# Expert weights of a mixture-of-experts layer multiplied unsplit in fp32, with 64 of TensorE's columns for each half of a slab's columns, and twelve slab slots

## The diff under test

Every expert slab is multiplied unsplit in fp32; ring, splitting, the sum of halves and the low part of the activations are gone. The stationary operand is 64 columns (the tokens). For each 128 rows, two matmuls follow each other: columns 0 to 511 of the slab into partitions 0 to 63 of one PSUM bank, columns 512 to 1023 into partitions 64 to 127 of the same bank. Units take turns at the two banks of `pt`. Each of an expert's 12 slabs has a slot of its own; six of the new ones lie where the mixers' split parts were, and they are first loaded as the mixers' last slabs are done with. A slot is loaded again when both halves' matmuls of its slab are done. The gather adds high and low part in PSUM (256 columns instead of 512), and the combining matmuls take 64 rows each instead of 128.

```diff
-SLOTS = 6
-NATIVES = (0, 4, 8)
-SPLITS = [s for s in range(SLABS) if s not in NATIVES]
...
-LOADS = (1, 2, 0, 3, 5, 6, 4, 7, 9, 10, 8, 11)
-DEEP = 4
...
+        slots = [raw[:, RAW, :, :], raw[:, LAST[0], :, :], gate_s[:, :, :].rearrange("p t (k n) -> p (t k) n", n=N),
+                 raw[:, LAST[1], :, :], raw[:, LAST[2], :, :]]
+        slots += [freed[:, RING * part + q, :, :] for q in LAST for part in range(2)] + [w(H2, 2048, 4)]
...
+            def first_free(s):
+
+                if s == 0:
+                    sp.wait_ge(turn_out, TURNS[("z", G - 1)] + 2)
+                elif s == 2:
+                    sp.wait_ge(mixed_ready, 2)
+                elif s in (1, 3, 4):
+                    sp.wait_ge(lo_ready, MIXER_SLABS - RAW + 1 + (1, 3, 4).index(s))
+                elif s < 11:
+                    sp.wait_ge(slab_used, MIXER_SLABS - RAW + 1 + (s - 5) // 2)
+                else:
+                    sp.wait_ge(turn_out, len(TURN_SPLIT))
+                    sp.wait_ge(h2_split, NT)
+
+            def expert(i, j, e, first=False):
+
+                for s in range(SLABS):
+                    if first:
+                        first_free(s)
                     else:
-                        sp.wait_ge(lo_ready, low_through(i, j, held))
...
+                        for b in range(2):
+                            sp.wait_ge(tile_done[b], done_through(i, j - 1, s))
+                    sp.dma_start(in_rows[s], expert_slab_source(e, s)).then_inc(slot_in[s], 16)
...
                 for part in range(2):
                     for t in range(NT):
-                        mm = pe.matmul(dst[:, GROUP * ROWS * part:GROUP * ROWS * (part + 1)],
-                                       h2s[part][:, t, P * c:P * (c + 1)],
-                                       p_tr[:, buf, t, :, :].rearrange("p e r -> p (e r)"),
-                                       start=t == 0, stop=t == NT - 1)
+                        mm = pe.matmul(dst, h2s[part][:, t, P * c:P * (c + 1)], p_tr[:, buf, t, :, :].rearrange("p e r -> p (e r)"),
+                                       start=part == 0 and t == 0, stop=part == 1 and t == NT - 1)
...
+                    for part in range(2):
+                        for b in range(2):
+                            rows = slice(ROWS * b, ROWS * (b + 1))
+                            mm = pe.matmul(pu[:, 2 * t + b, :], p_rt[rows, (j - 1) % 2, P * t:P * (t + 1)],
+                                           d_parts[rows, part, 0:N], start=False, stop=True, skip_group_check=True)
...
-                            if is_native(s):
-                                mm = pe.matmul(pt[:, b, :], operand[:, k, :].bitcast(F32), in_rows[slot_of(s)][:, kk, N * b:N * (b + 1)],
-                                               start=opens, stop=last and kk == 1)
-                            else:
-                                q = ring_of(j, s)
-                                for part, ring in enumerate((ring_hi, ring_lo)):
-                                    mm = pe.matmul(pt[:, b, :], operand[:, k, :], ring[q].rearrange("p a n -> p (a n)")[:, cols],
-                                                   start=opens and part == 0, stop=last and kk == 1 and part == 1)
...
+                def slab(s, operand):
+
+                    bank = (j + s // 4) % 2
+                    pe.wait_ge(slot_in[s], loads_of(i, j, s))
+                    for kk in range(2):
+                        k = 2 * (s % 4) + kk
+                        for b in range(2):
+                            mm = pe.matmul(pt[ROWS * b:ROWS * (b + 1), bank, :], operand[:, k, :], in_rows[s][:, kk, N * b:N * (b + 1)],
+                                           start=s == 8 and kk == 0, stop=s % 4 == 3 and kk == 1, skip_group_check=True)
+                            if kk == 1:
+                                mm.then_inc(tile_done[b], 1)
...
-                def hi_part(to, s):
-                    act.wait_ge(slot_in[slot_of(s)], loads_of(i, to, s))
-                    act.wait_ge(slab_used, used_through(i, to, ring_before(to, s)))
-                    act.activation(ring_hi[ring_of(to, s)], slots[slot_of(s)], ACT.Copy).then_inc(hi_ready, 1)
...
+                def down_hi():
+
+                    act.wait_ge(grow_ready, i * TURNED + (j + 1))
+                    for b in range(2):
+                        act.wait_ge(combined[b], i * (NT * TURNED) + NT * (j + 1))
+                        act.wait_ge(tile_done[b], done_through(i, j, SLABS - 1))
+                    act.activation(d_parts[:, 0, 0:N], pt[:, j % 2, :], ACT.Identity,
+                                   bias=zero[:, 0:1], scale=g_row[:, j % 2:j % 2 + 1]).then_inc(d_hi, 1)
...
-                def lo_part(to, s):
-                    dve.wait_ge(hi_ready, split_through(i, to, s))
-                    q = ring_of(to, s)
-                    dve.tensor_tensor(ring_lo[q], slots[slot_of(s)], ring_hi[q], ALU.subtract).then_inc(lo_ready, 1)
-
-                def summing(u, b):
-                    dve.wait_ge(half_ready, i * (4 * TURNED) + (4 * j + 2 * u + b + 1))
-                    at = slice(ROWS * b, ROWS * (b + 1))
-                    dve.tensor_tensor(summed[at, :], pt[at, b, :], other_half[at, :], ALU.add).then_inc(sum_read, 1)
```

More of the change, by code:

```diff
@@ L82 @@
 MIXER_SLABS = FIRST_SLAB[-1] + 2
+LAST = [g % RAW for g in range(MIXER_SLABS - RAW, MIXER_SLABS)]
+RAW_SLOTS = {LAST[0]: 1, LAST[1]: 3, LAST[2]: 4}
 LAST_WOS = FIRST_SLAB[INDEX[("wos", 0)]] + 6
@@ L120 @@
 _turns("h2", 4, True)
[L123 to L153, removed]
 QT, KT, VV, QN, SQ, PROBS, PT, LN1 = 0, 2048, 4096, 6144, 7168, 8192, 9728, 4096
@@ L258, in decoder_layer @@
         pb = ctx.enter_context(nc.psum_tensor("pb", [P, N], F32))
-        slot_in = [sem(f"slot_in{i}") for i in range(SLOTS)]
-        raw_in = slot_in[:RAW]
+        slot_in = [sem(f"slot_in{i}") for i in range(SLABS)]
+        raw_in = [slot_in[RAW_SLOTS[q]] for q in range(RAW)]
         x_in = [sem(f"x_in{t}") for t in range(NT)]
@@ L276, in decoder_layer @@
         slab_used = sem("slab_used")
+        tile_done = [sem(f"tile_done{b}") for b in range(2)]
         consts = sem("consts")
@@ L373, in decoder_layer @@
         at_out = sem("at_out")
[L374 to L378, removed]
+        act_turned = sem("act_turned")
         d_hi = sem("d_hi")
         d_lo = sem("d_lo")
-        combined = sem("combined")
+        combined = [sem(f"combined{b}") for b in range(2)]
         final = sem("final")
@@ L422, in decoder_layer, with done_through @@
         narrow_t = dtb[0:64, 0:4, :].rearrange("p a b -> p (a b)")
-        slots = [raw[:, q, :, :] for q in range(RAW + 1)] + [gate_s[:, :, :].rearrange("p t (k n) -> p (t k) n", n=N), w(H2, 2048, 4)]
+        slots = [raw[:, RAW, :, :], raw[:, LAST[0], :, :], gate_s[:, :, :].rearrange("p t (k n) -> p (t k) n", n=N),
+                 raw[:, LAST[1], :, :], raw[:, LAST[2], :, :]]
+        slots += [freed[:, RING * part + q, :, :] for q in LAST for part in range(2)] + [w(H2, 2048, 4)]
         in_rows = [a.rearrange("p (k u) n -> p k (u n)", k=2) for a in slots]
         def loads_of(i, j, s):
[L430 to L449, removed]
+            before = sum(len(range(q, MIXER_SLABS, RAW)) for q in range(RAW) if RAW_SLOTS[q] == s)
+            return i * (16 * TURNED) + 16 * (before + j + 1)
+        def done_through(i, j, s):
+            return i * (TURNED * SLABS) + (j * SLABS + s + 1)
         slot = sb("slot", [P, NT, TABLE])
         gate = sb("gate", [P, NT, TABLE])
-        esel = sb("esel", [64, TABLE])
+        esel = sb("esel", [P, TABLE])
         count = sb("count", [P, EXPERTS])
@@ L478, in _ @@
                     g += 1
[L480 to L487, removed]
-                    else:
-                        sp.wait_ge(lo_ready, low_through(i, j, held))
[L490 to L501, removed]
+            def first_free(s):
[14 more added lines that the diff above has]
+                        first_free(s)
+                    else:
+                        for b in range(2):
+                            sp.wait_ge(tile_done[b], done_through(i, j - 1, s))
+                    sp.dma_start(in_rows[s], expert_slab_source(e, s)).then_inc(slot_in[s], 16)
             for e in range(EXPERTS):
-                expert(*divmod(e, TURNED), e)
+                expert(*divmod(e, TURNED), e, e == 0)
             sp.wait_ge(tables, 2)
@@ L605, in _ @@
             pool.dma_start(br_row[:, :], b_router.partition_broadcast(P).rearrange("p a d -> p (a d)")).then_inc(route_in, 16)
-            pool.memset(b_gu[2 * EXPERTS:P, :].bitcast(F32), 0.0).then_inc(cleared, 1)
-            for i in range(2):
-                pool.dma_start(work[32 * i:32 * i + 32, BRAW:BRAW + 2048], b_gate_up[0]).then_inc(bias_in, 16)
+            halves = b_gate_up[0].rearrange("e (u b n) -> b e u n", u=2, b=2)
+            for i in range(4):
```

(142 more changed lines are left out.)

197 lines of the change are left out of this document (51 added, 146 removed).

## What the kernel has to compute

```python
def moe_ffn(h, w_router, b_router, w_gate_up, b_gate_up, w_down, b_down):
    # h: (256, 1024); w_gate_up: (32, 1024, 2048); w_down: (32, 1024, 1024)
    logits = jnp.matmul(h, w_router) + b_router
    top_vals, top_idx = lax.top_k(logits, 4)
    gates = jax.nn.softmax(top_vals, axis=-1)
...
    def expert_block(args):
        xblk, e = args
        gu = jnp.matmul(xblk, w_gate_up[e]) + b_gate_up[e]
        g = jnp.minimum(gu[:, 0::2], 7.0)
        u = jnp.clip(gu[:, 1::2], -7.0, 7.0)
        act = (u + 1.0) * (g * jax.nn.sigmoid(1.702 * g))
        return jnp.matmul(act, w_down[e]) + b_down[e]
    # each token receives the sum of its four experts' rows, each times its gate
```

## The kernel as it stood

| | |
|---|---|
| time, median of 3 | 1526.23 us |
| profiled execution: its time / its span | 1525.65 us / 1523.9 us |
| PE, DVE, ACT, POOL busy | 96%, 79%, 68%, 13% of the span |
| granted TensorE clock, mean | 0.989 |
| first expert's first matmul | 463 us |
| DMA | 470.38 MB, mean 309 GB/s |
| a 1 MB slab of the experts, issue to landing | 8.7 to 11.5 us (medians of the groups) |
| a 1 MB slab of `w_in` in the mixer | 5.1 us |
| waits of SyncE's queue for a slot, expert loads | over 900 us in all |

### Its profile

The page is one execution under the profiler, slowest core; times in us unless marked ns, Lnnn a source line. Parts: engine busy times, 40 slices in busy tenths (PEclk is TensorE's granted clock), DMA queues, the critical chain, the costliest instruction groups (busy, mean ns, idle before and its releaser), DMA issues.

```text
span 1523.9 us, 17344 instructions
## 1 busy us (share of the span) xinstructions
PE 1470.5 (96%) x6721; PEld 1074.2 (70%) x6721; DVE 1201.9 (79%) x1246; ACT 1028.8 (68%) x1068; POOL 194.1 (13%) x102
## 2 busy tenths in 40 slices
PE   5999999999969999999999999999999999999997
PEld 4877799888756676667666767666767666666665
DVE  4767577777668888888888888888888888888886
ACT  4655566365446777777777777777777777777774
POOL 2000001221201111111112111112111112111111
PEclk9999999999979999999999999999999999999998
DMA  8443354343548999999999999999999999999994
GB/s 256 166 140 123 114 185 177 121 164 101 182 165 295 375 394 386 386 388 383 373 382 389 390 395 384 370 382 392 388 386 388 376 379 386 387 389 381 377 373 178
DMA packets 136521, 470.38 MB, mean 309 GB/s; under 512 B 7540, under 2 KB 7616, under 8 KB 136368
## 3 DMA queue, kind: packets, MB, share of 16 engines
q1 hardware_dynamic: 134736, 464.02, 81.8%
q0 software_dynamic: 1696, 5.17, 1.3%
HBM read 468.12 MB, written 1.05 MB: 308 GB/s over the span
## 4 chain that ended last, share of the span: by engine, by line
PE 79%; DMA 9%; DVE 7%; ACT 3%; issue 2%; POOL 1%; DVEq 0%; SPq 0%; ACTq 0%
PE pt L1015 27%; PE pt L1010 17%; PE pu L646 15%; DMA work<-in_w_gate_up 7%; PE pu L684 5%; PE pu L986 3%; PE pt L1028 2%; DVE w_lo L1906 2%; PE pb L956 2%; DMA work<-in_w_down 1%; PE pt L710 1%; PE pb L1049 1%; PE pa L1041 1%; DVE deep_lo L1906 1%; ACT w_hi L1388 1%
## 5 line engine op out<-in xcount | busy, mean ns | idle before, releaser
L1906 DVE TENSOR_TENSOR w_lo<-raw,w_hi 128x2048 fp32r<-128x2048 f32 x142 | 323.3, 2285 | 52.3 <-ACT w_hi L1388 52.2
L1388 ACT ACTIVATE w_hi<-raw 128x2048 fp32r<-128x2048 f32 x142 | 269.8, 1911 | 42.4 <-DMA raw<-in_w_gate_up 29.7
L1015 PE MATMUL pt<-w_hi,part_b 128*128 128x512 f32 x576 | 246.7, 428 | 0.0
L1010 PE MATMUL pt<-raw,part_b 128*128 128x512 f32 x512 | 240.4, 592 | 0.0
L1015 PE MATMUL pt<-w_lo,part_b 128*128 128x512 f32 x576 | 225.4, 391 | 0.0
L625 POOL TENSOR_TENSOR w_lo<-work,w_hi 128x2048 fp32r<-128x2048 f32 x24 | 109.7, 4571 | 705.7 <-ACT w_hi L1388 705.7
L646 PE MATMUL pu<-w_hi,part_a 128*128 128x512 f32 x512 | 169.7, 404 | 7.3 <-DVE w_lo L1504 5.4
L1504 DVE TENSOR_TENSOR w_lo<-raw,w_hi 128x2048 fp32r<-128x2048 f32 x56 | 128.7, 2317 | 49.0 <-ACT w_hi L1133 49.0
L1010 PEld LDWEIGHTS pt<-raw,part_b 128*128 128x128 f32 x512 | 96.8, 189 | 82.2 <-issue 76.7
L1911 DVE TENSOR_TENSOR summed<-pt,other_half 64x512 f32<-64x512 f32 x128 | 88.2, 689 | 65.7 <-ACT other_half L1398 64.4
L1015 PEld LDWEIGHTS pt<-w_lo,part_b 128*128 128x128 f32 x576 | 108.4, 188 | 31.5 <-issue 11.5
(11 more groups left out here) (304 smaller groups left out, 2658.1 us busy)
## 6 DMA issues: line engine op xcount, KB each, us to landing
raw<-in_w_gate_up SPq DMA_DIRECT2D x192, 1024.0 KB, 10.1
raw<-in_w_down SPq DMA_DIRECT2D x64, 1024.0 KB, 11.4
raw<-in_w_in SPq DMA_DIRECT2D x40, 1024.0 KB, 5.1
gate_s<-in_w_gate_up SPq DMA_DIRECT2D x32, 1024.0 KB, 10.1
work<-in_w_gate_up SPq DMA_DIRECT2D x32, 1024.0 KB, 11.5
gate_s<-in_w_down SPq DMA_DIRECT2D x32, 1024.0 KB, 11.3
work<-in_w_down SPq DMA_DIRECT2D x32, 1024.0 KB, 8.7
raw<-in_w_o_ssd SPq DMA_DIRECT2D x8, 1024.0 KB, 5.1
```

The lines of the kernel that those rows point to most:

```text
L1010: mm = pe.matmul(pt[:, b, :], operand[:, k, :].bitcast(F32), in_rows[slot_of(s)][:, kk, N * b:N * (b + 1)], start=opens, stop=last and kk ...
L1015: mm = pe.matmul(pt[:, b, :], operand[:, k, :], ring[q].rearrange("p a n -> p (a n)")[:, cols], start=opens and part == 0, stop=last and k ...
L1388: act.activation(ring_hi[ring_of(to, s)], slots[slot_of(s)], ACT.Copy).then_inc(hi_ready, 1)
L1906: dve.tensor_tensor(ring_lo[q], slots[slot_of(s)], ring_hi[q], ALU.subtract).then_inc(lo_ready, 1)
```

## A guess before measuring

Loading alone was taken to bound the experts: 390 MB from 465 us at 390 GB/s take 1000 us, ending at 1465; about 12 us behind the last slab and 2 us between span and time make 1479 us, range 1430 to 1502.

## Measured

Change in run time: -5.7%.

The changed kernel takes 1440.03 us (median, 1438.96 to 1442.87) beside 1526.86 us of the kernel before (four runs of each): ratio 0.9431, 95% interval 0.9411 to 0.9452, so 87 us or 5.7% faster. The prediction was 1479 us in a range of 1430 to 1502.

A forecast was written before the change was run, and what follows sets the result against it.

The forecast's parts named there:

- the halves overlap: Experts' matmuls: two matmuls using different column halves run side by side, a slab costs about 1.8 us, an expert some 26 us.
- loads would then set the pace: Experts after the change: TensorE falls behind the DMA engines as a limit, and loading alone sets the pace.
- What rate they have: Expert loads after the change: 390 GB/s taken, between 384 and 412, as twelve slots keep more loads waiting.
- The 390 MB that it counted from 465 us on: Expert loads: the other 372 of 384 slabs, taking 1000 us at 390 GB/s and ending at 1465 us.
- the sum would have come out: Whole kernel: loads end at 1465 us, about 12 us follow, 2 us between span and time, 1479 us in all.
- two limits stood side by side: Experts before: TensorE busy 397 of 400 us, about 32.4 us an expert; DMA at 384 GB/s, 32.8 us for twelve slabs.
- its optimistic end: Expert loads: at 412 GB/s, the best stretch, the 390 MB would need 947 us.
- taking the splits away is beside the path: Experts: the change takes the splits from ScalarE and VectorE, which are off the path; no size given.
- The slots: Start of the experts: twelve slabs, not eight, are in or under way at 465 us.
- The end: Behind the last slab: its matmuls, two passes for down rows, combining, the sum and the store, about 12 us.

## Afterwards

### Why the prediction was right in direction and in its main mechanism, and 39 us too high

**Main cause.** The kernel became 87 us faster because TensorE's work for an expert fell from 32.5 to 26.2 us (each measured with half the bytes loaded, where TensorE is hardly ever short of data), so that it stopped setting the pace; the loads took over, with 12.58 MB for an expert at 409 GB/s, 30.8 us. The fall to 26.2 us rests on the two halves of the columns working side by side: with both matmuls of a block sent to the same half a slab took 3.48 us instead of 1.77, and the kernel 1967 us. That the loads then ran at 409 GB/s rests on the splits being gone too: the kernel before, with the splits kept and 8 us less of matmuls for an expert, stayed at 379 GB/s and 1541 us. Of the 87 us, 59 are the pace of the experts, 22 the head start of slabs loaded ahead of them, and 5.5 lie outside the experts.

**That the halves overlap: right.** The prediction read it from four small fp32 matmuls that took 0.49 us instead of 0.92, and forecast 1.8 us for a slab and 26 us for an expert; measured 1.77 and 26.2. The Trainium skill, "TensorEngine Tiling (Array Packing)", section Theoretical Speedup, gives up to 2x for a dimension of at most 64. The traces agree: 3.48 over 1.77 is 1.97, for long fp32 matmuls too.

**That loads would then set the pace: right.** With only half of each slab loaded the changed kernel took 1309 us.

**What rate they have: the step that failed.** The prediction took 390 GB/s, a little above the mean of 384 that the experts had before, as it held the DMA engines to be at their limit there. It went up to 390 because twelve slots keep more loads waiting, and that reason was wrong too: the changed kernel with six slots instead of twelve also ran at 409 GB/s. The 390 MB that it counted from 465 us on take 1000 us at 390 GB/s and 954 us at the measured 409: 46 us less, and the sum would have come out at 1433 us, 7 us below the measured time. About 4.5 us of those 7 are the last loads, in which the rate falls off. Windows view of the kernel after (columns: stretch, length, busy PE, PEld, DVE, ACT, POOL, granted clock, DMA share, GB/s):

```profile
1410.00:1415.00 5.00, 4.75 (x24) 1.71 (x22) 0.00 (x0) 0.61 (x2) 0.00 (x0) 1.00 1.03 410
1415.00:1418.00 3.00, 2.98 (x16) 1.22 (x14) 1.16 (x4) 0.84 (x3) 0.00 (x0) 1.00 0.82 333
1418.00:1420.00 2.00, 1.55 (x8) 0.37 (x6) 0.85 (x2) 0.00 (x0) 0.00 (x0) 1.00 0.62 248
1420.00:1422.00 2.00, 2.00 (x12) 0.57 (x8) 0.00 (x0) 0.00 (x0) 0.00 (x0) 1.00 0.51 211
1422.00:1424.00 2.00, 2.00 (x14) 0.98 (x16) 0.00 (x0) 0.39 (x1) 0.00 (x0) 1.00 0.27 104
```

From 1415 to the last slab's arrival at 1424.7 some 2.1 MB were moved, 5.2 us' worth at 409 GB/s. One more us is that the profiled execution was the faster one, 1438.97 beside the median of 1440.03.

**That before the change two limits stood side by side: wrong in part.** The prediction had TensorE and the DMA engines both at their limit, the latter at 384 GB/s. With only half of each slab loaded the kernel before took 1516 us instead of 1527: the loads cost at most 0.7%. The DMA engines' busy share of 1.01 did not mean that 384 GB/s was all they could do: within one expert it was 1.03 at 412 GB/s and 0.97 at 343. The rate over 20 us windows, 412 at best, was in the prediction as its optimistic end and was the number to use: 409 came out. The Trainium skill, "DMA: Bandwidth & Descriptors", section Bandwidth, gives 341 GB/s for a single 1 MB transfer and 425 for 16 MB, one core loading; the 409 of 1 MB loads queued behind each other lies between them, and it lies above the about 358 GB/s that the same section has as each core's share when both cores of a memory stream, where here one core ran.

**That taking the splits away is beside the path: too simple.** The prediction called the splits on ScalarE and VectorE off the path. TensorE's saving alone would not have been enough: the kernel before without the matmuls of the low parts, 8 us less of TensorE work for an expert with all splits kept, took 1541 us, no less than before; with only half of each slab loaded as well it took 1410. There a load came so late that its split, and the sum of halves behind it, stopped TensorE for 3.7 us in each expert. With a slot that is free as soon as its slab is multiplied, even six slots keep the loads at 409 GB/s (1456 us). Idle copies and subtractions, as many as the splits on ScalarE and VectorE, cost the changed kernel nothing (1442 us), so it is not their traffic. The exact way in which the late slots lower the rate is not settled.

**The slots.** Twelve instead of six are worth 16 us (1456 against 1440 us), about what six slabs more at the start come to (15.4 us). The prediction, which counted twelve slabs in or under way at 465 us instead of eight, had this right in kind.

**The end: right.** The prediction took 12 us from the last slab's arrival to the end; TensorE began on that slab at 1424.8 and the span ends at 1437.2, 12.4 us.

### What to carry to other kernels

When a change takes the work off the engine that sets the pace, price what takes over by the best rate that it shows in short windows, not by its mean and not by its busy share: the mean of the kernel before, 384 GB/s, hid stretches at 412. This holds where the change also gives the buffers back early, as here; with the splits kept, less work for TensorE left the rate at 379. Loading half the bytes, with the same instructions, tells in one run which side sets the pace. When at most 64 rows are multiplied by wide weights, feed each half of TensorE's columns its own part of the weights: an unsplit fp32 slab took 1.77 us here and a split one 1.84 us (eight one-pass matmuls of 0.23 us), and splitting, its ring and its hold on the slots go away together.

### What the runs showed of the hardware that was not expected

- Queued loads of 1 MB reached 409 GB/s with 13.2 us from issue to landing (six slots) and with 18.5 us (twelve): more loads under way only lengthened each one's time.
- Near its top the DMA engines' busy share hardly follows the rate: 0.97 at 343 GB/s, 1.01 at 384, 1.03 at 409. With half of each slab loaded it was 0.58 at 194 and 0.73 at 241.
- 17 us of copies and 18 us of subtractions for an expert, all in SBUF, did not slow loads at 409 GB/s.
- Removing 8 us of TensorE work for an expert did not make the kernel faster (1541 against 1528 us): in the wait that it opened the granted clock fell, to 0.52 over 6 us in the expert looked at, and the mean over the experts fell from 1.00 to 0.91. One execution of each was compared.
